# One decoder step on one core: sliding-window steps over 28 chunks, outputs a step later, mLSTM heads four chunks apart

## What was changed

The steps begin at the chunks of `SWA_AT`, with gaps of four and three. The matmuls of a step's outputs (`swa_av`, on TensorE) stand one step later than before, behind the transposes of the step after it and the scores of the one after that; `swa_out` names their eviction by ScalarE and VectorE, in the next chunk. The turns of V go one to a chunk and into bank `M[2]`, which the transposes of the probabilities use too. The mLSTM heads begin at chunk 63 and are four apart; the last one begins at chunk 75, as before.

```diff
-V_BEFORE = {2: 4, 5: 8, 7: 12}
-V_AFTER = (2, 5, 7)
+SWA_AT = (33, 37, 40, 43, 47, 50, 54, 57, 60)
+V_BEFORE = {2: 4, 4: 8, 6: 12}
+V_TURNED = (1, 1, 3, 3, 5, 5)
+HEAD_AT = 63
...
-            return M[i % 2] if i < 6 else M[3 * (i % 2)]
+            return M[2] if i < 6 else M[3 * (i % 2)]
...
-        for t in range(9):
+        for t, at in enumerate(SWA_AT):
             if t:
-                beside[33 + 3 * t].append(("swa_probs", t - 1))
+                beside[at].append(("swa_probs", t - 1))
             if t < 8:
-                beside[33 + 3 * t].append(("swa_scores", t))
-                beside[34 + 3 * t] += [("swa_exp", t), ("swa_norm", t)]
-            if t:
-                beside[34 + 3 * t].append(("swa_out", t - 1))
+                beside[at].append(("swa_scores", t))
+                beside[at + 1] += [("swa_exp", t), ("swa_norm", t)]
+            if t > 1:
+                beside[at].append(("swa_av", t - 2))
+                beside[at + 1 - t // 8].append(("swa_out", t - 2))
+        beside[SWA_AT[8] + 1] += [("swa_av", 7), ("swa_out", 7)]
...
-        for g, c in enumerate((38, 46, 53, 60)):
-            if g < 3:
-                beside[c] += [("v_turn", 2 * g), ("v_turn", 2 * g + 1)]
-        beside[58].append(("m_expo", 0))
-        beside[59] += [("m_exps", 0), ("m_zero",)]
+        for i, c in enumerate((38, 39, 45, 46, 52, 53)):
+            beside[c].append(("v_turn", i))
+        beside[HEAD_AT - 2].append(("m_expo", 0))
+        beside[HEAD_AT - 1] += [("m_exps", 0), ("m_zero",)]
         for h in range(MH):
-            at = 60 + 5 * h
+            at = HEAD_AT + 4 * h
...
-            beside[at + 4].append(("m_expo", h + 1))
+            beside[at + 3].append(("m_expo", h + 1))
...
             def swa_scores(t):
-                if t in V_BEFORE:
-                    pe.wait_ge(sem["v_out"], V_BEFORE[t])
...
             def swa_probs(t):
                 pe.wait_ge(sem["prob"], t + 1)
+                if t + 1 in V_BEFORE:
+                    pe.wait_ge(sem["v_out"], V_BEFORE[t + 1])
...
                 else:
-                    pe.wait_ge(sem["a_hi"], t)
-                    pe.wait_ge(sem["a_lo"], t)
+                    pe.wait_ge(sem["pw_out"], t)
+                    pe.wait_ge(sem["pn_out"], t)
+                if t > 1:
+                    pe.wait_ge(sem["a_hi"], t - 1)
+                    pe.wait_ge(sem["a_lo"], t - 1)
...
-            def swa_out(t):
+            def swa_av(t):
                 pe.wait_ge(sem["pw_out"], t + 1)
                 pe.wait_ge(sem["pn_out"], t + 1)
+                if t == 7:
+                    pe.wait_ge(sem["a_hi"], t)
+                    pe.wait_ge(sem["a_lo"], t)
...
             def v_turn(i):
                 pe.wait_ge(sem["tile_out"], 2 * VM + 4 * (i // 2) + i % 2 + 1)
                 if i < 6:
-                    pe.wait_ge(sem["sw_max"], V_AFTER[i // 2])
+                    pe.wait_ge(sem["pw_out"], V_TURNED[i])
+                    pe.wait_ge(sem["v_out"], 2 * i)
```

More of the change, by code:

```diff
@@ L799, in _ @@
                       dec_probs=dec_probs, dec_out=dec_out, dec_turn=dec_turn, swa_scores=swa_scores, swa_probs=swa_probs,
-                      swa_out=swa_out, v_turn=v_turn, m_scores=m_scores, m_turn=m_turn, m_num=m_num)
+                      swa_av=swa_av, v_turn=v_turn, m_scores=m_scores, m_turn=m_turn, m_num=m_num)
             for c in range(4 * WOUT):
```

## What the kernel has to compute

```python
h = rms_norm(x, norm_mix); proj = h @ w_in            # 4360 columns
qk_m, new_conv = causal_conv(qk_m, conv_buf, conv_w, conv_b)
h_m, C, n, m = mlstm_chunkwise(q_m, k_m, v_m, ig, fg, C0, n0, m0)    # 4 heads
h_m = rms_norm(h_m, m_out_norm) * sigmoid(o_m)
s = where(valid, q_a @ k_a.T * HD**-0.5 + bias, NEG)                 # 16 heads
p = softmax(concat([s, sink]))[..., :Lk]; a_out = p @ v_a
x = x + concat([h_m, a_out]) @ w_out
x = x + cross_attend(rms_norm(x, norm_x), mem_k, mem_v, ...)
x = x + square(relu(rms_norm(x, norm_ffn) @ w_up)) @ w_down
```

## Where the time went without the edit

| | before |
|---|---|
| median of three runs | 1340.34 us |
| profiled execution: its own time, its span | 1339.22 us, 1337.4 us |
| TensorE busy | 1320.4 us (99%) |
| VectorE, ScalarE, GpSimd busy | 860.1, 633.6, 111.6 us |
| granted clock of TensorE | 1.0 |
| share of TensorE in the chain that ended last | 88% |

### Its profile

The page is one execution under the profiler, slowest core; times in us unless marked ns, Lnnn a source line. Parts: engine busy times, 40 slices in busy tenths (PEclk is TensorE's granted clock), DMA queues, the critical chain, the costliest instruction groups (busy, mean ns, idle before and its releaser), DMA issues.

```text
span 1337.4 us, 27593 instructions
## 1 busy us (share of the span) xinstructions
PE 1320.4 (99%) x10144; PEld 1297.3 (97%) x10144; DVE 860.1 (64%) x1316; ACT 633.6 (47%) x922; POOL 111.6 (8%) x155
## 2 busy tenths in 40 slices
PE   7999999999999999999999999999999999999999
PEld 7999989989999989999999999999999999999999
DVE  7767888775765469776444776445777445677443
ACT  7675666677444466443333444333434333444331
POOL 0022001110523113001000001000001000000000
PEclk9999999999999999999999999999999999999999
DMA  9985445645846976547645457754456754445553
GB/s 380 322 234 188 138 142 185 213 158 199 304 156 194 296 284 231 184 154 291 237 166 164 158 173 260 258 167 162 157 173 230 287 167 162 166 157 195 174 164 127
DMA packets 77692, 272.72 MB, mean 204 GB/s; under 512 B 8604, under 2 KB 17644, under 8 KB 75952
## 3 DMA queue, kind: packets, MB, share of 16 engines
q1 hardware_dynamic: 59184, 215.49, 47.1%
q0 software_dynamic: 18304, 56.31, 12.7%
q10 hardware_dynamic: 144, 0.09, 0.0%
HBM read 259.11 MB, written 13.77 MB: 204 GB/s over the span
## 4 chain that ended last, share of the span: by engine, by line
PE 88%; DVE 6%; ACT 2%; issue 2%; DMA 2%; SPq 0%; DVEq 0%; ACTq 0%
PE g L544 84%; PE m L544 3%; DVE arena L1483 1%; DMA raw<-in_stream 1%; DVE wlo L1497 1%; DVE arena L1480 1%; ACT arena L1006 1%; ACT whi L1024 1%; DVE b_lo L1483 0%; DMA arena<-in_memT 0%; DVE small L1758 0%; PE m L769 0%; DVE small L1480 0%; ACT b_hi L1006 0%; DVE arena L1476 0%
## 5 line engine op out<-in xcount | busy, mean ns | idle before, releaser
L1497 DVE TENSOR_TENSOR wlo<-raw,whi 128x1024 fp32r<-128x1024 f32 x388 | 476.9, 1233 | 309.3 <-ACT whi L1024 288.4
L1024 ACT ACTIVATE whi<-raw 128x1024 fp32r<-128x1024 f32 x388 | 409.0, 1059 | 460.8 <-PE g L544 398.6
L544 PE MATMUL g<-a_hi,whi 128*128 128x288 f32 x1632 | 354.1, 298 | 0.9 <-ACT a_hi L1006 0.9
L544 PE MATMUL g<-a_lo,whi 128*128 128x288 f32 x1632 | 349.4, 295 | 0.0
L544 PE MATMUL g<-a_hi,wlo 128*128 128x288 f32 x1632 | 348.5, 295 | 0.0
L544 PE MATMUL g<-b_hi,whi 128*128 128x288 f32 x1344 | 289.2, 297 | 1.1 <-DVE arena L1480 1.0
L544 PE MATMUL g<-b_lo,whi 128*128 128x288 f32 x1344 | 288.0, 295 | 0.0
L544 PE MATMUL g<-b_hi,wlo 128*128 128x288 f32 x1344 | 286.4, 294 | 0.0
L544 PEld LDWEIGHTS g<-a_hi,whi 128*128 128x128 f32 x1632 | 260.9, 188 | 5.0 <-issue 2.0
L544 PEld LDWEIGHTS g<-a_hi,wlo 128*128 128x128 f32 x1632 | 261.7, 187 | 0.0
L544 PEld LDWEIGHTS g<-a_lo,whi 128*128 128x128 f32 x1632 | 261.5, 188 | 0.0
(11 more groups left out here) (187 smaller groups left out, 777.2 us busy)
## 6 DMA issues: line engine op xcount, KB each, us to landing
raw<-in_stream SPq DMA_DIRECT2D x388, 512.0 KB, 3.5
arena<-v_scratch POOLq DMA_DIRECT2D x8, 2048.0 KB, 13.8
arena<-in_state_C POOLq DMA_DIRECT2D x16, 512.0 KB, 11.8
arena<-in_kdT POOLq DMA_DIRECT2D x8, 512.0 KB, 9.8
arena<-in_cache_mem_v POOLq DMA_DIRECT2D x8, 512.0 KB, 9.1
out_s_C<-arena POOLq DMA_DIRECT2D x8, 512.0 KB, 5.6
arena<-in_xT SPq DMA_DIRECT2D x4, 576.0 KB, 8.4
arena<-in_memT SPq DMA_DIRECT2D x4, 512.0 KB, 7.2
```

Of the source, the lines that this page charges most:

```text
L544: return pe.matmul(out, lhsT, rhs, start=start, stop=stop, skip_group_check=True)
L1024: act.activation(whi[:, s], raw[:, s], ACT.Copy).then_inc(sem["hi_done"], 1)
L1497: dve.tensor_tensor(wlo[:, s], raw[:, s], f32(whi[:, s]), SUB).then_inc(sem["chunk_split"], 1)
```

## Timing with the edit

Change in run time: +0.4%.

The changed kernel takes 1344.82 us (median of seven runs, 1343.47 to 1345.69) beside 1340.16 us for the kernel before on the same chip: a ratio of 1.004, with a 95% interval of 1.003 to 1.0049. It is slower by 4.7 us. The profiled execution took 1344.82 us itself; its span is 1343.0 us, against 1337.4 us before.

A forecast was written before the change was run, and what follows sets the result against it. The prediction took TensorE to bound the kernel where the change acts; 2.6 us of old waits and 0.6 us of merged groups, 3.2 us together, less some tenths for new waits, gave 1337.3 us, range 1335.3 to 1340.8 us.

The forecast's parts named there:

- old waits that go: Sliding steps: TensorE's idle 0.7 us before step 0's transposes, 0.7 before step 3's, 1.2 before a V turn vanish, saving 2.6 us.
- a turn of V that finds its bank free: Sliding steps: V turns in a bank waiting only for an eviction made chunks earlier, so its 1.2 us wait goes.
- merged groups: Sliding steps: 16 small groups of TensorE matmuls instead of 19, at about 0.2 us each, saving 0.6 us.
- heads without idle time: mLSTM heads: four chunks apart still leave VectorE and ScalarE room, so TensorE stays without idle time.
- some tenths: Allowance, in tenths of a microsecond, taken back from the 3.2 us saving for small new waits.
- strongest way to slower: V pairs and three heads: six waits of 1.2 us, 7.2 against 3.2 us saved, 1344.3 us; slower by over 0.2%: chance 0.13.

## Afterwards

### Why the prediction was wrong

The forecast was 1337.3 us, faster by 3 us, out of four steps: old waits that go, a turn of V that finds its bank free, merged groups, and heads without idle time. The second failed, and it makes 7.1 us of the 7.5 us missed. The rest is two smaller new waits, 1.6 and 0.5 us, for which the prediction had taken "some tenths", in part made up by groups that paid more than counted.

**The main cause.** The changed kernel is slower because the turn of the fifth V tile moved from chunk 53 to chunk 52, one chunk behind the one that finishes that tile, and two small groups of TensorE's matmuls that had stood between the two no longer do, so that TensorE came to the turn 6.0 us sooner. VectorE didn't: it scales the tile only after the end of a sliding step's softmax, which the change had put into the list of the chunk that finishes the tile. TensorE stood idle for 4.8 us at that turn, its granted clock fell from 1.00 to 0.50, and the chunk behind it took 5.80 us instead of 3.52: 4.8 + 2.3 = 7.1 us lost at one place. With the turn back behind chunk 53 and the softmax one chunk later, and the rest of the change as it is, the kernel took 1337.37 us, against 1339.78 us for the kernel before on the same chip and 1344.82 us for the change. Either edit alone took the wait to 1.6 or 1.3 us, kept the clock whole, and brought the time to 1340.24 or 1338.72 us.

**The step that failed: the change "lets V turn in a bank that waits for an eviction made chunks earlier".** The prediction took the bank for the condition that decides when a turn can run. It looked at the wait for the bank and at that for the previous turn's eviction, and both are in the diff. A turn has a third condition that the diff does not touch, `tile_out`: its V tile must have been scaled. VectorE does that at the end of its list for a V tile's last chunk, so the date of the tile is a place in a queue. Before the change both tiles were scaled at least 0.4 us ahead of their turns. VectorE's scaling kept its distance behind the chunk that finishes the tiles (8.0 us before, 7.7 us after), with the softmax of step 5 now in the place where the maximum of step 6 had stood. TensorE's way from that chunk to the turn fell from 9.4 to 3.4 us: 3.2 us for the chunk, 2.8 us for the two small groups that the steps' new chunks and the later outputs took out of it. The prediction put nothing for this wait; it measured 4.8 us. With the turn alone back behind chunk 53, 1.6 us of it remained, which is the groups' part. The other remedy is on VectorE's side, where the order cost shows openly: it idled 1.08 us for ScalarE's exponentials with the ready V tiles behind them. On the Trainium skill's page "TensorE: Matmul & The Clock Gate" (Part 1, on the array's architecture) stands that "ACT/DVE are strict FIFO". By that rule a wait of one entry holds up all behind it, and the traces agree: the scaling began at 215.19 us, behind the softmax, and at 211.59 us with the softmax moved behind it.

**The other side was seen, but at the wrong turn.** The prediction's strongest way to slower was six waits of 1.2 us and 1344.3 us: three at the second turn of a pair, for ScalarE's eviction of the first, and three in the heads. Of the six one came, 1.6 us at the first pair, and it is still there in the kernel of 1337.37 us. The figure of 1344.3 us lies near the measured 1344.82 us by chance: what filled it was another wait, and the clock, which the prediction left out.

**The clock.** All sums took a wait to cost its own length. The clock made the long one dearer by half: 2.3 us on 4.8. The same page of the Trainium skill says in Part 1 that "the default state is throttled, and activity releases the throttle"; this trace agrees, with 0.50 from the end of the 4.8 us idle into the first 5 us of matmuls, and 1.00 before and after. Waits of 1.3 and 1.6 us for the same tile left the clock at 1.00.

**What held.** The three waits of the kernel before, 0.7 + 0.7 + 1.2 us, went as forecast. Heads four chunks apart brought no wait of TensorE, and put alone into the kernel before they left it at 1339.78 us beside 1339.78 us, with an interval of -1.6 to +0.9 us. Merged groups paid as estimated for each one, and more in sum: where TensorE never waits, a sliding step with its three chunks took 12.54 us before (197.63 to 210.17) and 12.34 us after (189.23 to 201.57), 0.2 us less. Seven of the eight outputs now stand in a group with transposes and scores, so that is 1.4 us. The prediction counted only 0.6 us, because it set the split turns of V against them at 0.2 us each; a turn alone costs 3.52 - 3.18 = 0.34 us (3.18 us being a chunk's 24 matmuls), two of them about the 0.66 us that a pair cost before (3.84 us with its chunk, from 153.47 to 157.31), so splitting is nearly free.

**The sum, by the profiled spans.** Saved: 2.6 us of old waits and 1.4 us of groups. Lost: 4.8 us at the third pair, 2.3 us of clock, 1.6 us at the first pair, 0.5 us before the last step's transposes. That is +5.2 us. Two waits outside the change differ as well, 2.1 against 0.9 us ahead of it and 0.3 against 1.0 us behind it, which makes +5.7 us; the spans differ by 5.6 us and the medians by 4.7 us. Without the third pair's two terms the sum is -1.4 us; the kernel with both edits, the turn back and the softmax later, has a span 1.8 us shorter than before. Executions of one kernel lie 2 to 3 us apart, so the sum can't be held to the spans more closely than that.

### What to carry to other kernels

When a consumer is moved in a static schedule, list every condition it waits for, also those that the diff leaves alone, and for each find the producer's place in its own engine's queue: readiness is a position in that queue, and other work in the list ahead of it delays it. Count the consumer's way as well, with every small piece that no longer stands between producer and consumer: here these cost nearly as much slack (2.8 us) as the chunk itself (3.2 us). A piece with less than a microsecond of slack can't be moved up by a chunk. If the bounding engine is TensorE, price a long idle time above its length, by what the trace shows the clock to do behind it.

### What the runs showed of the hardware that was not expected

One idle time of 4.8 us in an otherwise dense stream cost 2.3 us more through the clock, 0.50 for some 7 us in all; idle times of 1.3 and 1.6 us ahead of the turn of the same tile left the clock at 1.00. Each change from the weights' matmuls to a group of small ones and back cost about 0.2 us of TensorE's time (12.54 us for a step with two groups, 12.34 us for one with a single group, both with the same matmuls), which shows in the spacing of the matmuls and in none of the waits.
